# A weight ring of seven slots, and two more lent by memory that expert stages leave unused

**Trace summary.** How to read it: one execution, slowest core, us unless ns; L and a number is a source line. 1 busy time by engine, 2 the same in 40 slices (tenths; PEclk the granted TensorE clock), 3 DMA queues, 4 the chain that set the end, 5 groups by cost and what they waited for, 6 DMA issues and landing times.

```text
span 946.7 us, 24832 instructions
## 1 busy us (share of the span) xinstructions
PE 772.0 (82%) x11021; PEld 580.5 (61%) x11021; DVE 290.4 (31%) x823; ACT 202.7 (21%) x366; POOL 1.5 (0%) x10
## 2 busy tenths in 40 slices
PE   3799999998686986658997999998586989769564
PEld 2485674784565764437785888676464768547453
DVE  1203305414511221011223699814721122111112
ACT  2214112405211111101114033324320112101010
POOL 0000000000000000000000000000000000000000
PEclk9799999999798999899998999999798889888988
DMA  9977976149489989999999565353079862999995
GB/s 356 378 295 277 326 249 221 71 178 368 166 363 416 399 355 426 414 425 419 421 325 310 179 238 206 109 209 127 1 279 423 367 267 105 416 426 419 420 421 242
DMA packets 70666, 284.18 MB, mean 300 GB/s; under 512 B 3520, under 2 KB 11840, under 8 KB 62016
## 3 DMA queue, kind: packets, MB, share of 16 engines
q1 hardware_dynamic: 70592, 283.05, 76.2%
HBM read 281.99 MB, written 1.05 MB: 299 GB/s over the span
## 4 chain that ended last, share of the span: by engine, by line
PE 56%; DMA 29%; DVE 8%; issue 3%; SPq 2%; ACT 2%; DVEq 0%; ACTq 0%
DMA ring<-w_up 18%; PE ps L798 12%; DMA ring<-w_down 9%; PE ps L670 6%; PE ps L597 6%; PE ps L814 6%; PE ps L779 3%; PE ps L404 3%; PE ps L510 3%; PE ps L447 3%; DMA ring<-ada_w 2%; PE ps L807 2%; DVE work L1230 1%; PE ps L651 1%; PE ps L422 1%
## 5 line engine op out<-in xcount | busy, mean ns | idle before, releaser
L798 PE MATMUL ps<-ring,work 128*32 128x128 f32 x6016 | 205.7, 297 | 86.5 <-DMA ring<-w_gate 44.2
L798 PEld LDWEIGHTS ps<-ring,work 128*32 128x32 f32 x6016 | 186.9, 120 | 105.6 <-issue 61.3
L814 PE MATMUL ps<-ring,work 128*32 128x256 f32 x1504 | 94.4, 391 | 13.7 <-DMA ring<-w_down 13.7
L1012 ACT ACTIVATE work<-ps 128x128 f32<-128x128 f32 x47 | 13.0, 277 | 406.4 <-PE ps L798 406.4
L1417 DVE TENSOR_TENSOR work<-ps,work 128x128 f32<-128x128 f32 x47 | 13.7, 291 | 269.3 <-PE ps L798 269.3
L814 PEld LDWEIGHTS ps<-ring,work 128*32 128x32 f32 x1504 | 52.5, 113 | 41.7 <-DMA ring<-w_down 16.6
L1230 DVE SCALAR_TENSOR_TENSOR work<-work,vecs 128x256 f32<-128x256 f32 x176 | 70.0, 480 | 0.0
L779 PE MATMUL ps<-work 32*128 32x256 f32 x816 | 63.4, 425 | 6.6 <-issue 3.9
L670 PE MATMUL ps<-hT,ring 128*128 128x256 f32 x256 | 58.0, 389 | 3.9 <-ACT hT L858 3.9
L1012 ACT ACT_TABLE_LOAD x47 | 60.3, 1283 | 1.2 <-issue 0.3
L670 PEld LDWEIGHTS ps<-hT,ring 128*128 128x128 f32 x256 | 49.4, 195 | 13.8 <-issue 6.8
(11 more groups left out here) (247 smaller groups left out, 744.2 us busy)
## 6 DMA issues: line engine op xcount, KB each, us to landing
ring<-w_gate SPq DMA_DIRECT2D x32, 2048.0 KB, 16.8
ring<-w_up SPq DMA_DIRECT2D x32, 2048.0 KB, 20.8
ring<-w_down SPq DMA_DIRECT2D x32, 2048.0 KB, 22.8
ring<-ada_w SPq DMA_DIRECT2D x24, 2048.0 KB, 11.3
ring<-pw SPq DMA_DIRECT2D x8, 1024.0 KB, 11.9
ring<-w_uq SPq DMA_DIRECT2D x3, 1536.0 KB, 10.2
ring<-w_dqkv SPq DMA_DIRECT2D x2, 2048.0 KB, 20.8
ring<-w_o SPq DMA_DIRECT2D x2, 2048.0 KB, 9.7
```

The source lines that it names most:

```text
L798: ins = mm(PS[BLK * q:BLK * q + BLK, i, 0:P], hgb[:, k, :], w[:, k, q * P:(q + 1) * P], start=(k == 0), stop=(k == KD - 1))
L814: ins = mm(PS[BLK * q:BLK * q + BLK, 3, 0:T], aT[:, k * BLK:(k + 1) * BLK], down[:, k, q * T:(q + 1) * T], start=(k == 0), stop=(k == KF - 1))
L1012: A(sg, PS[:, 0, 0:P], ACT.Silu).then_inc(silu_done[l], 1)
```

**Old kernel.**

- median of 3 runs: 947.07 us (945.33 to 949.17)
- profiled execution: 949.35 us, of which the span is 946.7 us
- TensorE busy: 772.0 us (82% of the span)
- VectorE, ScalarE busy: 290.4 us (31%), 202.7 us (21%)
- weights' DMA queue: 283.05 MB, 76.2% of the 16 engines' time
- granted TensorE clock: 0.926 of full

**Computes.**

```python
mod_all = jnp.einsum('bd,lde->lbe', jax.nn.silu(c), ada_w) + ada_b[:, None, :]
for i in range(DEPTH):                       # DEPTH = 2
    h = rms_norm(x, norm1_g[i]) * (1 + scale1) + shift1
    y = mla_mixer(h, ...) if i % 2 == 0 else conformer_conv_mixer(h, ...)
    x = x + gate1 * y
    h = rms_norm(x, norm2_g[i]) * (1 + scale2) + shift2
    gates = route(h, router_w, router_bias)  # two experts of one group of four, per token
    x = x + gate2 * moe_ffn(h, gates, w_gate[i], w_up[i], w_down[i])

def moe_ffn(h, gates, w_gate, w_up, w_down):
    out = jnp.zeros_like(h)
    for e in range(N_EXPERTS):               # 16
        a = jax.nn.silu(h @ w_gate[e]) * (h @ w_up[e])      # 1024 -> 512
        out = out + gates[..., e:e + 1] * (a @ w_down[e])   # 512 -> 1024
    return out
```

**Modification.**

`RING` becomes 7, and two further slots (`EXTRA`) get a place of their own in the table of memory: `expert_slots`, 2 x 16 KB on each partition, laid over `token_rows`, `hT`, `rstd` and the first part of `root`, which for this are placed one behind the other. A function `slot_plan` works out the slot of each unit and the unit that was in it before. In each expert phase, units 0 to 6 take ring slots; unit 7 (up of expert 2) and unit 8 (down of expert 2) take the two lent slots, for which SyncE waits for `gather_done` and `wtok_ready` (`wait_token_rows`); from then on nine slots go round, and at the phase's end the lent ones drop out. A gate unit is given back on `g_done` in place of `u_done`.

```diff
--- before.py
+++ after.py
@@ -53,7 +53,8 @@
 EPS = 1e-6
 SCALE = float(QK) ** -0.5
 
-RING = 6
+RING = 7
+EXTRA = 2
 SLOT_F = KD * 512
 BLK = 32
 MAXB = E + 15
@@ -122,6 +123,24 @@
     return 2 if u[0] == "pw1" else 1
 
 
+def slot_plan(units):
+
+    slot, last = [], []
+    queue = [(s, None) for s in range(RING)]
+    n = 0
+    for phase in units:
+        for i, u in enumerate(phase):
+            if u[0] in ("gate", "up", "down") and i == RING:
+                queue = [(RING + s, None) for s in range(EXTRA)] + queue
+            s, m = queue.pop(0)
+            queue.append((s, n))
+            slot.append(s)
+            last.append(m)
+            n += 1
+        queue = [(s, m) for s, m in queue if s < RING]
+    return slot, last
+
+
 def build(nc, xT, vec, con, rbias, pos, ada_w, w_dqkv, w_uq, w_ukv, w_o, pw1, pw2, w_gate, w_up, w_down, out):
     ctx = ExitStack()
     with ctx:
@@ -134,7 +153,6 @@
         PS = ctx.enter_context(nc.psum_tensor("ps", [P, 8, 512], F32))
         RINGS = sb("ring", [P, RING * SLOT_F])
         XT = sb("XT", [P, KD, T])
-        hT = sb("hT", [P, KD, T])
         V = sb("vecs", [P, NVEC + E])
         C = sb("consts", [P, NCON])
         rb = sb("router_bias", [P, E])
@@ -144,14 +162,17 @@
         sel = sb("unit_sel", [P, BLK])
         lane = sb("lane_numbers", [P, 2])
         ada_sb = sb("ada_partials", [P, 512])
-        rstd = sb("rstd", [P, 512])
-        root = sb("root", [P, 512])
         eps = sb("eps", [P, 2])
         tab = sb("block_table", [1, 2, NTAB], I32)
         WORK = sb("work", [P, NWORK])
+        with nc.sbuf_tensor("expert_slots", [P, EXTRA * SLOT_F], F32) as EXPERT:
+            pass
         with nc.sbuf_tensor("mixer_high", [P, NHIGH], F32) as HIGH:
             pass
-        TOK = sb("token_rows", [P, 2 * NT * D + NT * SLOTS], F32R)
+        TOK = sb("token_rows", [P, NHIGH], F32R)
+        hT = sb("hT", [P, KD, T])
+        rstd = sb("rstd", [P, 512])
+        root = sb("root", [P, 512])
 
         def view(at, *shape, of=None):
             n = 1
@@ -227,7 +248,7 @@
             return [sem(n) if times is None else [sem(f"{n}{i}") for i in range(times)] for n in names]
 
         x_in, vec_in, con_in, rb_in, pos_in = sems("x_in vec_in con_in rb_in pos_in")
-        landed = sems("landed", RING)[0]
+        landed = sems("landed", RING + EXTRA)[0]
         sc_zero, sel_ready, pad_zero = sems("sc_zero sel_ready pad_zero")
         silu_c, ada_done, ada_rows, ada_turned, ada_stored, mods_ready = sems(
             "silu_c ada_done ada_rows ada_turned ada_stored mods_ready")
@@ -263,13 +284,16 @@
         units = unit_plan()
         all_units = [u for ph in units for u in ph]
         at_of = {u: n for n, u in enumerate(all_units)}
+        slot_of, last_in = slot_plan(units)
 
         def unit_shape(u):
             return {"dqkv": (KD, 64 if u[1] == 2 else 512), "ukv": (KKV, 2048), "uq": (KQ, 512),
                     "down": (KF, D)}.get(u[0], (KD, 512))
 
         def slot_ap(n):
-            s = n % RING
+            s = slot_of[n]
+            if s >= RING:
+                return EXPERT[:, (s - RING) * SLOT_F:(s - RING + 1) * SLOT_F]
             return RINGS[:, s * SLOT_F:(s + 1) * SLOT_F]
 
         def unit_ap(u):
@@ -292,10 +316,10 @@
         def landings(u):
 
             n = at_of[u]
-            return 16 * sum(dmas_of(all_units[m]) for m in range(n + 1) if m % RING == n % RING)
+            return 16 * sum(dmas_of(all_units[m]) for m in range(n + 1) if slot_of[m] == slot_of[n])
 
         def wait_unit(eng, u):
-            eng.wait_ge(landed[at_of[u] % RING], landings(u))
+            eng.wait_ge(landed[slot_of[at_of[u]]], landings(u))
 
         def nth(j, per=1, more=0):
 
@@ -356,13 +380,20 @@
                     if kind == "gate" and i == 0:
                         sp.wait_ge(table_ready, l + 1)
                     blocks = sp.value_load(tab[0:1, l, TAB_CUM + i:TAB_CUM + i + 1], min_val=1, max_val=MAXB)
-                    sp.wait_ge((dn_done if kind == "down" else u_done)[l], blocks)
+                    sp.wait_ge({"gate": g_done, "up": u_done, "down": dn_done}[kind][l], blocks)
+
+            def wait_token_rows(l):
+
+                sp.wait_ge(gather_done, KD * (l + 1))
+                sp.wait_ge(wtok_ready, NT * (l + 1))
 
             sp.dma_start(V[:, 0:NVEC], vec).then_inc(vec_in, 16)
             for n, u in enumerate(all_units):
-                s = n % RING
-                if n >= RING:
-                    wait_released(n - RING)
+                s = slot_of[n]
+                if last_in[n] is not None:
+                    wait_released(last_in[n])
+                elif s >= RING:
+                    wait_token_rows(u[2])
                 if u[0] == "pw1":
                     src = pw1.rearrange("(k p) (h n) -> h p k n", p=P, h=2)[:, :, :, 256 * u[1]:256 * u[1] + 256]
                     for half in range(2):
```

**Forecast.** The weight queue's idle time was taken as the quantity to count; gains of 15.9 us (layer 0) and 27.3 (layer 1), 43.2 together, took 949.35 to 906.2, less 2.3 to the median: 904 us, range 897 to 915.

**Effect.** Run time went down by 4.3%.

The changed kernel takes 906.39 us (median of 4 runs, 904.27 to 908.03) beside 948.12 us for the kernel before (4 runs, 945.33 to 949.53): a ratio of 0.957, with an interval of 0.954 to 0.960. Forecast were 904 us and a range of 897 to 915. Two later measurements beside other experiments gave 0.9595 (0.956 to 0.963) and 0.9591 (0.956 to 0.962), so the last half per cent is not settled by any one of them.

What follows compares the result with a forecast made beforehand.

Steps and rivals of the forecast that it cites:

- The lent slots start 6.0 and 5.1 us earlier than the first release: Start of both expert stages: lent slots wait only for gather and token weight rows, so the queue starts that much earlier.
- The seventh unit costs nothing: Ahead of each expert stage: one more unit of 4.98 us is fetched in idle queue time, costing the mixers nothing.
- Layer 0 has no idle stretch: Layer 0's expert stage: queue never idle after the lent start; last unit lands at 464.1 us, 17.4 us earlier.
- the allowance: Both expert stages: 1.5 us taken off each stage's gain for transfers that land late without a known reason.
- The 10 us lost inside layer 0 before: Layer 0, kernel before: 219.3 us for units needing 209.2, counted as time the weight queue stood idle.
- Layer 1: expert 4's landing sets when experts 4 and 5 begin: Layer 1: expert 4 complete at 731.0 us, 10.6 us earlier; experts 4 and 5 then hold TensorE for eight blocks.
- Layer 1's last landing: End of layer 1's expert units: last one lands at 908.1 us instead of 936.9, 28.8 us earlier.
- Gate units released by their own product: Expert stages: gate slot comes free 1.75 us earlier, counting only where the queue stands idle for a gate unit.
- Slower transfers, the third rival: Lent memory or longer lines slow 82 units; 0.53 us each cancels the gain; chance 0.03 slower, 0.02 within 0.5%.
- A higher clock, in the fourth rival: Expert stages: no late landings and TensorE less often on a low clock, three to five us more, 900 us; chance 0.13.
- Code stalls, the second rival: Layer 1's experts 4 and 5, layer 0's last four: two more open stalls cost 11.6 us, 916 us; chance 0.13.
- The rule weighed ahead: TensorE's "issue" waits of 2.58 and 2.72 us: a taken branch outside the loaded code pages forces a fetch first.

Runs made afterwards that it cites:

- lent_late: The changed kernel, with the lent slots also waiting for block 0's up product; 914.93 us, ratio 0.967 to the kernel before.
- down16: The changed kernel, with down units fetched as 16 KB rows and gate and up products taking every fourth column; 981.93 us, ratio 1.039 to the kernel before.
- quarter: The changed kernel, with expert units in ring slots fetching only a quarter of their rows (wrong numbers); 841.18 us, ratio 0.889 to the kernel before.

**Why the prediction came out.**

The time is 2.4 us above the forecast and inside the range; the gain of the medians is 41.7 us where 43.2 were summed. In the two profiled executions layer 0's stage is 14.8 us shorter, where 15.9 were summed, and layer 1's 29.4, where 27.3 were. The mechanism held, with one step wrong in its cause (expert 4's, below) and a hit in layer 1 that is partly luck. Step by step:

- *The lent slots start 6.0 and 5.1 us earlier than the first release.* Right: 255.88 us, 2.2 us ahead of block 0, and 672.59 us, 1.3 us ahead. What it is worth is shown in layer 0 (some 8.4 us in `lent_late`) and stays open in layer 1.
- *The seventh unit costs nothing.* Right. The stretch between the last down product of layer 0 and the first gate product of layer 1 is 189.85 us, where it was 189.80.
- *Layer 0 has no idle stretch, last landing at 464.1 (465.6 with the allowance), last block at 483.* The share is 1.01 to the end; the last unit landed at 466.7 and the last down product ended at 484.0. The late landings took 2.6 us, not the 1.5 allowed.
- *The 10 us lost inside layer 0 before.* The prediction put them down to a queue that stands idle. By its landings the queue stood idle there for 0.1 us only, ahead of the issue at 342.22 us. The rest are transfers that took longer than 4.98 us from landing to landing: 7.9 and 8.2 us after an empty line, 5.5 to 5.9 after a short one, one of 6.6 in a full one. The changed kernel lost 6.6 us in this way. The forecast for layer 0 is summed from landings and did not depend on this.
- *Layer 1: expert 4's landing sets when experts 4 and 5 begin.* This step was wrong in its cause. TensorE came to expert 4's gate product at 711.70 us, 5.4 us after that unit had landed (issued at 683.27 us, landed 23.0 us later). The down unit, the last of the expert, was issued at 690.60 us and landed at 716.3; its product began at 718.5. So TensorE was some 2.2 us later than the landings allowed. It had lost its time to its own stalls in experts 1 to 3, by the chain of waits of the changed kernel:

```profile
673.85 3.70 PE ps L829 x128
...
686.66 1.55 issue
...
692.75 1.68 issue
...
705.04 2.21 issue
...
708.79 3.20 PE ps L845 x32
712.00 2.27 PE ps L829 x69
...
720.37 1.64 PE ps L829 x60
...
742.08 3.49 PE ps L829 x127
745.57 2.29 issue
...
751.87 3.49 PE ps L829 x128
```

- *The size of that step.* Expert 4's first block ended 46.5 us after the first gate product (673.85 to 720.37). It was 55.6 us before (688.89 to 744.44), so 9.0 earlier, not 10.6. Against that, expert 5's first block took 9.8 us (742.08 to 751.87) and not the 13.1 us of before. So the gate unit of expert 8 was issued 94.3 us into the stage, where 96.0 (784.9 less 688.9) were summed, and the idle stretch was 5.9 us and not 9.2.
- *Layer 1's last landing.* 892.8 less 673.85 is 218.95 us; summed were 908.1 less 688.9, 219.2, and 220.7 with the allowance. Two misses of opposite sign nearly cancelled (1.6 us too much for expert 4, 3.3 too little for expert 5), and the allowance was not needed in this execution. The stage of the changed kernel measured 220.9, 223.8 and 220.3 us in three profiled executions, so an agreement within 1 us is luck.
- *Gate units released by their own product.* It brought 7.1 us in a ring of six, all of it in layer 1, and 0 to 2 us in nine slots. Only in layer 1 was the queue idle for a gate unit for long, as the step says.
- *Slower transfers, the third rival.* Not seen: 420 GB/s at the fullest beside 421, with up to seven units in line, and 4.89 to 5.10 us between most landings as before.
- *A higher clock, in the fourth rival.* The granted clock of layer 1's stage rose from 0.89 to 0.94, in layer 0 it stayed at 0.94. What the rise alone brought was not measured.
- *Code stalls, the second rival.* They did come into the open in part: before gate and up products TensorE waited 23.7 us in 15 waits with "issue" as the reason, where it was 12.8 us in 7. First the kernel before, then the changed one:

```profile
PE ps L798 <- issue: 12.8, 7, 3.0
...
PE ps L829 <- issue: 23.7, 15, 3.7
```

At the two places that the rival named next to nothing was added: 0.4 and 2.3 us in the first blocks of layer 1's experts 4 and 5 (2.7 in that of expert 5 before) and 1.3 us in layer 0's last four experts (1.3 before). The one new group that moved the end is that of experts 1 to 3 of layer 1, 2.2 us as said above. The others were made good, as TensorE came to wait for landings again behind them, from 368 us in layer 0 and from 852 us in layer 1.

The rule weighed ahead, on taken branches ("Runtime: NRT & Kernel Launch" of the Trainium skill, section on instruction fetch mechanics), is not borne out as the whole cause. `down16` has the same loops and branches at the same places and showed no wait of over 0.2 us with that reason in either stage; its only idle time ahead of 4992 products is 1.5 us. A block there takes 11.1 us and not 7.24. Nor is a busy DMA queue the cause: `quarter` had the stalls at DMA shares of 0.67 and 0.53, `down16` had none at 0.75 (700 to 975 us). In the kernel before, the changed kernel and `quarter`, every such wait of over 0.4 us lies in the first block of an expert, behind experts of one block too (3.0 us in layer 1's expert 7, before), and none in the 15 blocks that repeat one. So in these runs the stalls go with two things: an expert's code passed for the first time, and a TensorE that goes through it fast. What exactly is late was not measured.

**What to carry to other kernels.**

When a queue of weights is the bound, count the queue's idle stretches, not its busy share, and give every extra slot a price there: in these runs it was worth about one fetch ahead of each stage and one for each idle stretch inside (19.5 us for the seventh slot, where four fetches are 20). Parts that fill the same idle time do not add up (54.5 us singly, 37 to 42 together). Check such a count by stage and not by its sum alone, as misses of opposite sign can cancel. Memory that is in use only part of the time can be lent for the rest; the time at which it comes free told here where the queue was full from there on (layer 0). And a layout that saves 0.17 us on a transfer is dear if it makes the engine behind it read with a stride.

**What was not expected of the hardware.**

- *An issue can take long.* With six or seven units in line in layer 0, itself not counted, SyncE's DMA instruction for a gate unit took 5.1 to 12.4 us (12.44 at 387.88 us), where it takes 0.33; in the kernel before, with at most five in line, no expert unit took over 0.64. These long ones ended when five units ahead were still to land. So of nine slots about six can be in line at a time. The unit issued at 401.83 landed 35.0 us later, which at 4.98 us are seven units, itself included. The queue did not idle (415 GB/s), so it cost nothing there, but a wait behind such an instruction on SyncE would be held up by as much.
- *Stride in the moving operand.* 128 columns of float32, 16 bytes apart, took 7.37 us for 128 products and not 3.49, 2.1 times as long; expected was 1.5 times.
- *No stalls at a slower pace.* With those products, the code stalls were gone: no wait of over 0.2 us with "issue" as the reason in either stage, where the changed kernel has up to 3.7 us.
